# SBUF start addresses of the matmul operands: pads before the stationary tiles, and a view of h 64 bytes lower for two stages

### Which function is being tuned?

```python
for layer in (0, 1):
    h = rms_norm(x, g_mix[layer])
    x = x + mixer[layer](h)                 # h @ w_in, attention of 16 heads, y @ w_out
    h = rms_norm(x, g_mlp[layer])
    x = x + square(relu(h @ w_up)) @ w_down # 1024 -> 4096 -> 1024
x = x + mlstm_mixer(rmsnorm(x, ml_norm))    # h @ w_in (1024 -> 4096), mLSTM, y @ w_out (2048 -> 1024)
x = x + nsa_mixer(rmsnorm(x, nsa_norm))     # h @ w_in, three kinds of attention, y @ w_out
return rmsnorm(x, final_norm)
```

### What was edited?

It allocates pads that nothing reads or writes: 128 bytes per partition before `h`, 128 before the stages' tiles, 192 before even `y`, 224 before odd `y`, 160 before the mLSTM's `y`, 192 before the attention's gate weights. `h` gets 64 bytes more, and two views of that room: `h` starts 64 bytes into it, `h_moved` at its start. The mLSTM and the last attention write and read `h_moved`, all others `h`. The mLSTM's `y_lo` becomes a tile of plain size.

```diff
     const = sb(ctx, "const", [P, const_n])
+    sb(ctx, "pad_h", [P, 32])
...
-        def __init__(self, name, gain, banks):
-            self.gain, self.banks = gain, banks
+        def __init__(self, name, gain, banks, h):
+            self.gain, self.banks, self.h = gain, banks, h
...
-    h = sb(big, "h", [P, KT, 2, S], F32R)
+    H_SHIFT = 16
+    h_room = sb(big, "h", [P, H_SHIFT + KT * 2 * S], F32R)
+    h_moved = h_room[:, 0:KT * 2 * S].rearrange("p (k x s) -> p k x s", k=KT, x=2)
+    h = h_room[:, H_SHIFT:H_SHIFT + KT * 2 * S].rearrange("p (k x s) -> p k x s", k=KT, x=2)
     h_hi, h_lo = h[:, :, 0, :], h[:, :, 1, :]
+    hm_hi, hm_lo = h_moved[:, :, 0, :], h_moved[:, :, 1, :]
...
     mlo_at = sb(big, "mlo_stats", [P, 5, TT])
+    sb(big, "pad_stage", [P, 32])
...
+    sb(es, "pad_even_y", [P, 48])
     ey_hi = sb(es, "even_y_hi", [P, KT, S], F32R)
...
-    e_turned = Turned("ein", sm("g_mix0"), (4, 5, 6, 7))
+    e_turned = Turned("ein", sm("g_mix0"), (4, 5, 6, 7), h)
...
     oqg = sb(os_, "odd_qg", [P, 1])
+    sb(os_, "pad_odd_y", [P, 56])
     wf_hi = sb(os_, "wf_hi", [P, KT * HEADS], F32R)
...
+            sb(stack, "pad_ml_y", [P, 40])
             with ExitStack() as tmp:
                 self.C = sb(tmp, "ml_c", [P, ML_TILES, S])
                 self.K = sb(tmp, "ml_k", [P, ML_TILES, KW])
             self.y_hi = sb(stack, "ml_y_hi", [P, ML_TILES, S], F32R)
-            self.y_lo = sb(stack, "ml_y_lo", [P, ML_TILES, KW], F32R)[:, :, KW - S:KW]
+            self.y_lo = sb(stack, "ml_y_lo", [P, ML_TILES, S], F32R)
...
-                last = product(pe, dst, w_hi[slot][:, cols], w_lo[slot][:, cols], h_hi[:, k, :], h_lo[:, k, :],
+                last = product(pe, dst, w_hi[slot][:, cols], w_lo[slot][:, cols], hm_hi[:, k, :], hm_lo[:, k, :],
...
-    ml_turned = Turned("mlin", sm("ml_norm"), (4, 5, 6, 7))
+    ml_turned = Turned("mlin", sm("ml_norm"), (4, 5, 6, 7), h_moved)
...
+                sb(tmp, "pad_wg", [P, 48])
                 self.wg_hi = sb(tmp, "nsa_wg_hi", [P, KT * GW], F32R)
...
-            last = wide_half(pe, c, t, bank[2 + t][:, :], h_hi, h_lo, range(part * WIDE_KT, (part + 1) * WIDE_KT),
+            last = wide_half(pe, c, t, bank[2 + t][:, :], hm_hi, hm_lo, range(part * WIDE_KT, (part + 1) * WIDE_KT),
...
-    nsa_turned = Turned("nsin", sm("nsa_norm"), (4, 5, 6, 7))
+    nsa_turned = Turned("nsin", sm("nsa_norm"), (4, 5, 6, 7), h_moved)
```

More of the change, by code:

```diff
@@ L767, in act @@
                     act.wait_ge(self.turned.sem, self.turned.at(k // 2 + 1))
-                act.activation(h[:, k, 0, :], self.spot(k), ACT.Copy, scale=self.gain[:, k:k + 1])\
+                act.activation(self.h[:, k, 0, :], self.spot(k), ACT.Copy, scale=self.gain[:, k:k + 1])\
                    .then_inc(self.hi_done.sem, 1)
@@ L774, in dve @@
                     dve.wait_ge(self.hi_done.sem, self.hi_done.at(k + 2))
-                dve.scalar_tensor_tensor(h[:, k, 1, :], self.spot(k), self.gain[:, k:k + 1],
-                                         h[:, k, 0, :].bitcast(F32), ALU.mult, ALU.subtract).then_inc(self.lo_done.sem, 1)
+                dve.scalar_tensor_tensor(self.h[:, k, 1, :], self.spot(k), self.gain[:, k:k + 1],
+                                         self.h[:, k, 0, :].bitcast(F32), ALU.mult, ALU.subtract).then_inc(self.lo_done.sem, 1)
     class Stats:
@@ L1324, in build @@
     E_IN, E_OUT = FIRST["even_in"], FIRST["even_out"]
-    e_turned = Turned("ein", sm("g_mix0"), (4, 5, 6, 7))
-    m0_turned = Turned("m0in", sm("g_mlp0"), (4, 5, 6, 7))
+    e_turned = Turned("ein", sm("g_mix0"), (4, 5, 6, 7), h)
+    m0_turned = Turned("m0in", sm("g_mlp0"), (4, 5, 6, 7), h)
     e_norm = HeadNorm(es, "en", e_stats, 4, 5)
@@ L1334, in build @@
     ms = ExitStack()
-    o_turned = Turned("oin", sm("g_mix1"), (0, 1, 2, 3))
+    o_turned = Turned("oin", sm("g_mix1"), (0, 1, 2, 3), h)
     mlp0 = Mlp(ms, "mlp0", FIRST["mlp0"], m0_turned, e_out, m0_stats, (0, 1, 2, 3), (4, 5, 6, 7))
@@ L1415, in build @@
     O_IN, O_OUT = FIRST["odd_in"], FIRST["odd_out"]
-    m1_turned = Turned("m1in", sm("g_mlp1"), (0, 1, 2, 3))
+    m1_turned = Turned("m1in", sm("g_mlp1"), (0, 1, 2, 3), h)
     o_sq = sb(os_, "odd_x2", [P, TT, WIDE])
@@ L2267, in gates @@
                 w = slice(k * GW, (k + 1) * GW)
-                last = product(pe, bank[2][0:GW, 0:S], self.wg_hi[:, w], self.wg_lo[:, w], h_hi[:, k, :], h_lo[:, k, :],
+                last = product(pe, bank[2][0:GW, 0:S], self.wg_hi[:, w], self.wg_lo[:, w], hm_hi[:, k, :], hm_lo[:, k, :],
                                k == 0, k == KT - 1)
```

### Where does the old version spend its time?

One profiled execution on the slowest core, in us unless ns is written; L12 is line 12 of the kernel. 1 busy time (PEld: TensorE's weight loads), 2 busy tenths in 40 slices (PEclk: granted clock), 3 DMA queues, 4 the chain that ended last, 5 costly groups with the idle time before them and its releaser, 6 DMA issues.

```text
span 949.1 us, 14124 instructions
## 1 busy us (share of the span) xinstructions
PE 940.5 (99%) x5608; PEld 794.3 (84%) x5608; DVE 627.3 (66%) x1134; ACT 561.6 (59%) x926; POOL 98.3 (10%) x142
## 2 busy tenths in 40 slices
PE   9999999999999999999999999999999999999997
PEld 7777888888888777688888888999988889988876
DVE  6767687764446565568776354677479757677875
ACT  6697555553434776655554343556477547777774
POOL 0210000000000000000000007145002201311101
PEclk9999999999999999999999999999999999999999
DMA  9733455565554425146555556233333644421201
GB/s 366 311 130 129 171 222 177 183 216 177 178 203 152 169 97 178 45 138 221 190 197 187 185 212 217 90 133 134 134 133 104 229 171 178 169 99 45 90 23 45
DMA packets 22417, 152.59 MB, mean 161 GB/s; under 512 B 2512, under 2 KB 2768, under 8 KB 4944
## 3 DMA queue, kind: packets, MB, share of 16 engines
q1 hardware_dynamic: 21424, 148.25, 43.4%
q0 software_dynamic: 640, 3.15, 1.0%
q10 hardware_dynamic: 288, 0.30, 0.1%
HBM read 150.64 MB, written 1.05 MB: 160 GB/s over the span
## 4 chain that ended last, share of the span: by engine, by line
PE 96%; DVE 2%; ACT 1%; DMA 1%; issue 0%; SPq 0%; ACTq 0%; DVEq 0%
PE bank L188 20%; PE bank L190 20%; PE bank L189 20%; PE bank L1164 13%; PE bank L1165 6%; PE bank L930 2%; PE bank L2313 1%; PE bank L2322 1%; PE bank L954 1%; PE bank L2337 1%; PE bank L1600 1%; PE bank L943 1%; PE bank L760 1%; PE bank L1585 1%; PE bank L1577 1%; DMA raw<-in_chunks 1%
## 5 line engine op out<-in xcount | busy, mean ns | idle before, releaser
L158 DVE TENSOR_TENSOR w_hi_lo<-raw,w_hi_lo 128x2048 fp32r<-128x2048 f32 x121 | 277.5, 2296 | 138.2 <-ACT w_hi_lo L154 138.0
L154 ACT ACTIVATE w_hi_lo<-raw 128x2048 fp32r<-128x2048 f32 x135 | 257.6, 1911 | 108.8 <-PE bank L190 108.3
L1164 PE MATMUL bank<-h,w_hi_lo 128*128 128x512 f32 x512 | 181.2, 396 | 0.0
L1165 PE MATMUL bank<-h,w_hi_lo 128*128 128x256 f32 x512 | 144.4, 282 | 0.0
L188 PE MATMUL bank<-h,w_hi_lo 128*128 128x256 f32 x448 | 129.5, 289 | 0.1
L189 PE MATMUL bank<-h,w_hi_lo 128*128 128x256 f32 x448 | 125.2, 279 | 0.0
L190 PE MATMUL bank<-h,w_hi_lo 128*128 128x256 f32 x448 | 125.0, 279 | 0.0
L1164 PEld LDWEIGHTS bank<-h,w_hi_lo 128*128 128x128 f32 x512 | 96.2, 188 | 23.4 <-issue 0.2
L190 PE MATMUL bank<-w_hi_lo,mlp_u_lo 128*128 128x512 f32 x256 | 100.6, 393 | 0.0
L188 PE MATMUL bank<-w_hi_lo,mlp_u_hi 128*128 128x512 f32 x256 | 100.5, 393 | 0.0
L189 PE MATMUL bank<-w_hi_lo,mlp_u_hi 128*128 128x512 f32 x256 | 99.7, 390 | 0.0
(11 more groups left out here) (402 smaller groups left out, 1588.3 us busy)
## 6 DMA issues: line engine op xcount, KB each, us to landing
raw<-in_chunks SPq DMA_DIRECT2D x136, 1024.0 KB, 4.8
even_bias<-in_even POOLq DMA_DIRECT2D x8, 384.0 KB, 3.4
xres<-in_x SPq DMA_DIRECT2D x2, 512.0 KB, 5.3
raw<-in_chunks SPq DMA_DIRECT2D x2, 512.0 KB, 6.2
ml_z<-in_ml SPq DMA_DIRECT2D x1, 896.0 KB, 6.5
small<-in_small SPq DMA_DIRECT2D x1, 559.5 KB, 11.6
final_gain<-in_fnorm SPq DMA_DIRECT2D x1, 512.0 KB, 3.3
out<-final_xn SPq DMA_DIRECT2D x1, 512.0 KB, 2.6
```

What stands on the lines that cost most here:

```text
L154: act.activation(w_hi[slot][:, :], raw[slot][:, :], ACT.Copy).then_inc(hi_ready, 1)
L158: dve.tensor_tensor(w_lo[slot][:, :], raw[slot][:, :], w_hi[slot][:, :].bitcast(F32), ALU.subtract).then_inc(lo_ready, 1)
L1164: pe.matmul(dst[:, :], w_hi[slot][:, cols], h[:, k, :, :], start=(k == 0), stop=False)
L1165: last = pe.matmul(dst[:, 0:S], w_lo[slot][:, cols], h[:, k, 0, :], start=False, stop=(k == KT - 1))
```

### How fast was the old version?

| what | value |
|---|---|
| median of 3 runs | 950.94 us |
| the profiled execution, its own time | 950.89 us |
| its span in the profile | 949.1 us |
| TensorE busy | 940.5 us (99%), granted clock 0.999 |
| VectorE, ScalarE busy | 627.3 us (66%), 561.6 us (59%) |
| chain of waits that ended last | TensorE 96%, VectorE 2%, ScalarE 1%, DMA 1% |
| MLP down products (u stationary, 512 columns) | 768 matmuls |
| wide products with h stationary, 512 columns, by `product` | 504 matmuls |
| wide products with the mLSTM's y; with even y; with odd y | 192; 96; 96 matmuls |
| MLP up products (h moving) | 512 pairs of 512 and 256 columns |
| mLSTM and last attention, inputs (h moving, 256 columns) | 1344 matmuls, one starts 118 ns after another (10 in 1.18 us from 619.74 us on) |

### What happened to the run time?

Faster: a run takes 0.91% less time than it did.

The changed kernel takes 942.33 us (942.18 to 942.53, 4 runs), against 950.90 us before on the same chip: a ratio of 0.9909, with a 95% interval of 0.9895 to 0.9923. It is 8.6 us faster.

A forecast was written before the change was run, and what follows sets the result against it. TensorE was taken to bound the kernel, so only the distance between matmul starts counts. Savings of 6.9 us (wide form), 1.5 (MLP pairs) and 0.6 (inputs) sum to 9 us: 942 us, range 936 to 947.5.

The forecast's parts named there:

- The wide form: Matmuls of 512 columns with h, u or y stationary: operands moved to better addresses save 6.9 us.
- the inputs: 1344 matmuls of 256 columns in the mLSTM's and attention's inputs, h at 192: half a nanosecond each, 0.6 us saved.
- the rest: Everything else on the path: nothing moves and nothing is added.
- The bound: TensorE, busy 99% of the span and 96% of the chain of waits: only the distance between matmul starts counts.
- The addresses: Stationary places modulo 256: h 64, u 192, even y 0, odd y 224, mLSTM y 32; afterwards 0, attention's values 192.
- u's 1.6 us: 768 matmuls of 512 columns with the MLPs' u stationary save 2.1 ns each, 1.6 us.
- h with y: 512 columns: some 480 matmuls with h save 3.2 us, the values' 48 save 0.2; odd and mLSTM's y at most 1.9.
- The up products of the MLPs: 512 pairs of 512 and 256 columns, h moving from 64 to 0: 0 to 5 us saved, 1.5 taken.
- The way to the other side: Moving h at 0 or 192 meets stationary loads more often: 6 ns lost on 2368 matmuls, 958 us; slower 0.05.

### Why was the prediction right?

The main cause of the 8.6 us is that the distance between two matmul starts depends on where TensorE's stationary and moving operands lie to each other modulo 256 bytes, in a kernel where TensorE is busy 99% of the time. (A tile's place below is its start address modulo 256, counted from the start of the weights' buffers.) Moving all tiles together by 64 bytes left the time at 942.27 us; moving only the raw weights, which TensorE does not read, left it at 942.42; with nothing moved but the h of the mLSTM and of the last attention, the kernel before took 948.72 instead of 951.16; moving u, three of the y tiles and the lower view of h to other places, with h itself where the change puts it, brought it to 951.97. The other engines' traffic does not explain it: before the change the distance with h stationary was 233.2 ns where VectorE and ScalarE were both busy during at least 90% of it and 233.5 where both were busy during less than 10%. The prediction gave 942 us and 942.33 came out, but its terms were not all of the right size, and that the total fits so closely is luck. The wide form gave 1.9 us less than forecast and the inputs 2.3 us more, and the rest, forecast at nothing, lost 1.0 us (0.71 us between kinds of matmul and at the start, 0.30 us in 48 matmuls of 256 columns with h stationary).

**The bound.** It said that only the distance between starts counts, since TensorE is 99% busy and makes 96% of the chain of waits. That held: the differences of the distances, summed, move the last matmul's start by 8.55 us, and the other engines' busy times did not move. Here, with float32r operands and a load before each matmul of 512 columns, the distance was 227 to 234 ns at a granted clock of 0.999 before and 0.998 after. Why it moves with the operands' places, no run shows.

**The addresses.** Worked out from the tile sizes, they are those of the built programs (h at 130752 and the weights at 49280, which is 64 modulo 256; u 192, even y 0, odd y 224, the mLSTM's y 32; all at 0 in the kernel after, the lower view of h at 192), but for the mLSTM's low part of y, which stood at 64 and 32 bytes further with each tile. The last attention's y was overlooked: it went from 192 to 0 as well, which gained 0.08 us with 512 columns and lost 0.08 us with 256.

**The wide form**, 512 columns of weights streaming over h, u or y. It was forecast at 6.9 us and gave 5.0 us. The direction and the level were right: even y, which already stood at 0, had 227 ns in an undisturbed stretch (230 in the median over its short rows), and h and u came to 227 ns. u's 1.6 us came out as 1.64. The term that was too large is h with y: 3.4 us forecast for h and 2.31 measured, 1.9 us as the bound for both y and 0.95 measured. It took the 6.6 ns of one undisturbed stretch for every matmul, but many of them stand in short rows broken by attention work, and the first three distances of a row hardly changed: with h they saved 0.6 ns each and the others 5.4, with odd y they lost 1.8 ns and the others saved 5.4. Over all 501 distances with h the saving is 4.6 ns, over 188 of the mLSTM's y 3.9 ns, and over 85 of odd y 2.6 ns. The mLSTM's y stands in four rows of up to 120, so there it is not the edges: from the fourth distance of a row on the saving was 4.2 ns, less than with h at 64.

**The up products of the MLPs.** 1.5 us was forecast out of 0 to 5, and 1.67 came, but not as imagined: 6.5 ns a pair in MLP 0 and nothing in MLP 1, which has h and the weights at the same places. That the term fits is luck too.

**The inputs of the mLSTM and of the last attention** (256 columns of h streaming over the weights). 0.6 us was forecast, half a nanosecond for each of 1344 matmuls, and 2.88 us came. This is the step that was mis-sized, by a factor of five; some 0.4 us of it was given back right behind these rows. With only this view of h, at 192, put into the kernel before, the distance fell from 118 to 114 ns and the time by 2.4 us. With the view taken out of the changed kernel, and h at 0 there too, it rose to 120 ns and the time to 947.05 us. The rule "0 is best" was carried over from the wide form, so the view looked like a detail. The trace of before could have warned: 48 matmuls of 256 columns with h stationary at 64 started 113 ns apart, closer than the 118 of the inputs. The change made them slower, 120 ns, for 0.3 us.

**The way to the other side.** The prediction named it as 6 ns lost on each of the 2368 matmuls in which h moves over the weights. For 256 columns such a loss exists, but a third as large against the kernel before: at 0 the inputs take 120 ns instead of 118, which without the view would have cost some 2.6 us (1306 distances, 2 ns each). The view avoided it. That a moving h meets the stationary loads more often at some places was the author's guess; no trace shows such a meeting.

What is not shown is the mechanism. The traces show that weight loads overlap the matmuls (PEld is busy 84% of the span beside 99% of PE, in both kernels) and that the distances depend on places, but not what ties the one to the other, nor why the same places give two distances: 113 or 118 ns for the inputs, 347.0 or 353.5 ns for the pairs of the two MLPs. The places alone do not fix the distance.

### What carries over to other kernels?

When an engine is busy all the time at full clock, compare the start-to-start distances of the same instruction shape on different tiles: 233 against 227 ns stood in the trace before anything was changed, while the mean durations (390 to 396 ns with 512 columns) said little. If they differ, look at the operands' addresses relative to each other and move one tile at a time with pads; measure each shape by itself, since 0 was the best place with 512 columns (227 ns) and the worst of four with 256 (120 ns), and compare several stretches, since the same places can give two distances. Take a saving per instruction from the whole group rather than from its smoothest stretch.

### What did the runs show that was not expected?

The best place depends on the width of the moving operand. For 512 columns streaming over a stationary tile, the distance is 227 ns at 0, 229 at 192, 233 with h at 64, 232 at 128 and 160, and 234 at 96 and 224; the mLSTM's y, its high part at 32 and its low part in steps of 32, had 232. For 256 columns streaming over the weights it is 120 ns with the moving h at 0, 118 at 64, 119 at 128, and 113 or 118 at 192. Seen as the difference stationary minus moving, 192 gave 118 ns with h moving at 64 (but for 3 of 56 groups, see below) and with the attention's y stationary at 192, and 64 gave 113 or 118, with h moving at 192 as well as with h stationary at 64. The latter is shown by the kernel before and the kernel before with the view alone, in which these 48 matmuls have the same places. Timeline of TensorE, first before, then with the view alone:

```profile
22.52 0.28 PE L188 MATMUL bank<-w_hi_lo,h 128*128 128x256 f32 x1
...
23.54 0.28 PE L188 MATMUL bank<-w_hi_lo,h 128*128 128x256 f32 x1
...
22.53 0.28 PE L189 MATMUL bank<-w_hi_lo,h 128*128 128x256 f32 x1
...
23.59 0.28 PE L189 MATMUL bank<-w_hi_lo,h 128*128 128x256 f32 x1
```

Nine take 1.02 us, 113 ns each, in the one and 1.06 us, 118 ns each, in the other.

With h moving at 64 or 192, the inputs run in one of two rhythms. Taking them in 56 groups of 24 matmuls, the medians are 113 or 114 ns, or 118 ns: before the change 3 of 56 groups run at the faster one, after it 35, with the view alone 39, with only the raw weights moved 34, with all tiles shifted 28. With h at 0 or at 128 all medians are 119 or 120 ns. The kernel with all tiles shifted took 943.3 us in its profiled execution, with 28 fast groups, and its other runs go down to 940.6; that the number of fast groups makes this spread is not shown.

MLP 0 and MLP 1 have h and the weights at the same places, and yet a pair took 347.0 ns in the one and 353.5 in the other. In the kernel with u at 128 (and the y tiles and the lower view moved too), with h and the weights left where they were, this was exchanged. Timeline of TensorE of that kernel, up products of MLP 0 and then of MLP 1:

```profile
128.83 0.40 PE L1166 MATMUL bank<-h,w_hi_lo 128*128 128x512 f32 x1
...
132.37 0.40 PE L1166 MATMUL bank<-h,w_hi_lo 128*128 128x512 f32 x1
...
451.91 0.39 PE L1166 MATMUL bank<-h,w_hi_lo 128*128 128x512 f32 x1
...
455.38 0.39 PE L1166 MATMUL bank<-h,w_hi_lo 128*128 128x512 f32 x1
```

Ten pairs take 3.54 us in MLP 0 and 3.47 us in MLP 1. In the kernel after, the faster MLP has 343 and 350 ns in turn from one pair to the next. The pairs do not depend on whether the other engines are at work at the moment: in the kernel after, the mean is 346.2 ns in MLP 0 and 353.3 in MLP 1 where VectorE and ScalarE are both busy, and 346.2 and 353.2 where VectorE alone is. Whether what picks the rhythm is how the row begins, the PSUM banks (0 to 3 against 4 to 7), or where the other engines write was not tried and stays open; at 0.0065 us times 254 pairs it is worth 1.65 us an MLP.
